# A recurrent and attention block on eight cores: x tile 0 loaded first, the decay's preparation on Pool, near rows gathered in another order

## The edit

The load of x tile 0 is the first of the SyncE queue, then come the parameters and both first weight parts. ScalarE splits tile 0 before the two weight parts, and its table load and small parameter work move. The series for the decay moves from VectorE to Pool (26 steps instead of 17, with the reciprocal left on VectorE at tile 4). The identity's load waits for x tile 4. The first product on each unit waits for the high part of its weights only. The warm-up has 14 rounds instead of 24. Pool gathers the two high copies as soon as the high part of the tile is made, and the low copy when the low part is.

```diff
--- before.py
+++ after.py
@@ -198,10 +198,10 @@
     PARAMS[_name] = _at
     _at += _w
 N_PARAMS = _at
-WARM_UP = 24
+WARM_UP = 14
 FILL = 7
 FIRST = 2 * P
-PREP_STEPS = 17
+PREP_STEPS = 26
 
 
 def build(nc, x_d, x_own_d, par_d, rows_d, alibi_d, eye_d, w_d, wg_d, out_d):
@@ -350,7 +350,7 @@
         part_loaded = [sem(f"part_loaded{s}") for s in range(2)]
         part_hi_made, part_lo_made = sem("part_hi_made"), sem("part_lo_made")
         alibi_made = sem("alibi_made")
-        zeroed, prep_act, prep_dve = sem("zeroed"), sem("prep_act"), sem("prep_dve")
+        zeroed, prep_act, prep_done = sem("zeroed"), sem("prep_act"), sem("prep_done")
         row_made, x_tok_made = sem("row_made"), sem("x_tok_made")
         x_hi_made, x_lo_made, squared, summed, stat_mm, dev_made, rstd_made = (
             sem("x_hi_made"), sem("x_lo_made"), sem("squared"), sem("summed"), sem("stat_mm"), sem("dev_made"),
@@ -449,13 +449,14 @@
             def rest(s):
                 sync.dma_start(raw_of(s)[:, FIRST:UC], w_d[W_ROW[s]][:, FIRST:UC]).then_inc(w_loaded[RAW_SLOT[s]], 16)
 
-            sync.dma_start(par[:], par_d).then_inc(par_loaded, 16)
             for k in range(KD):
                 if k >= XS:
                     sync.wait_ge(x_lo_made, k - XS + 1)
                     sync.wait_ge(squared, k - XS + 1)
-                if k < 2:
-                    first_part(k)
+                if k == 1:
+                    sync.dma_start(par[:], par_d).then_inc(par_loaded, 16)
+                    first_part(0)
+                    first_part(1)
                 if k == 2:
                     rest(0)
                     rest(1)
@@ -471,18 +472,62 @@
         def _(pool):
             def mix(j):
 
-                pool.wait_ge(uc_lo_made, max(tile for tile, _, _ in NEAR[j]) + 1)
+                last = max(tile for tile, _, _ in NEAR[j])
+                pool.wait_ge(uc_hi_made, last + 1)
                 if j:
                     pool.wait_ge(unit_done, done("gate", max(i for i in NEAR if i < j)))
-                for third, part in enumerate((0, 1, 0)):
+                for third, part in ((0, 0), (2, 0), (1, 1)):
+                    if part:
+                        pool.wait_ge(uc_lo_made, last + 1)
                     row = third * STACK
                     for tile, first, n in NEAR[j]:
                         pool.dma_start(rd(mix_hl[row:row + n, 0, :]), rd(uc_hl[first:first + n, tile % 3, part, :]))\
                             .then_inc(mix_made, 16)
                         row += n
 
+            def prepare():
+
+                count = [0]
+
+                def chain(ins):
+                    count[0] += 1
+                    ins.then_inc(prep_done, 1)
+                    pool.wait_ge(prep_done, count[0])
+
+                def times(out, x, y):
+                    chain(nc.gpsimd.tensor_tensor(out, x, y, ALU.mult))
+
+                def scaled_by(out, x, c):
+                    chain(nc.gpsimd.tensor_scalar(out, x, c, None, ALU.mult))
+
+                def plus(out, x, c):
+                    chain(nc.gpsimd.tensor_scalar(out, x, c, None, ALU.add))
+
+                s, e, s2, poly = [sp[:, i, :] for i in range(4)]
+                pool.wait_ge(par_loaded, 16)
+                scaled_by(half_b[:], col("b_rg", 0, 2 * KR), 0.5)
+                pool.wait_ge(prep_act, 2)
+                plus(s, e, 2.0)
+                count[0] += 1
+                pool.wait_ge(prep_done, count[0])
+                times(s, e, s2)
+                times(s2, s, s)
+                scaled_by(poly, s2, 1.0 / 17)
+                for m in (15, 13, 11, 9, 7, 5, 3):
+                    plus(poly, poly, 1.0 / m)
+                    times(poly, poly, s2)
+                plus(poly, poly, 1.0)
+                times(poly, poly, s)
+                scaled_by(poly, poly, 4.0)
+                chain(nc.gpsimd.tensor_scalar(s2, col("lam", 0, KR), -2.0, 0.0, ALU.mult, ALU.max))
+                chain(nc.gpsimd.tensor_tensor(sp2[:], poly, s2, ALU.add))
+                scaled_by(s, sp2[:], -2.0)
+                assert count[0] == PREP_STEPS
+
             nc.gpsimd.memset(ones[:], 1.0).then_inc(zeroed, 1)
             nc.gpsimd.memset(u_raw[:, 0:TAPS - 1], 0.0).then_inc(zeroed, 1)
+            prepare()
+            pool.wait_ge(x_loaded[4], 16)
             pool.dma_start(eye[:], eye_d).then_inc(eye_loaded, 16)
 
             for j in sorted(NEAR)[:-1]:
@@ -538,8 +583,8 @@
                             pe.wait_ge(x_lo_made, k + 1)
                         for s in range(2):
                             n = U["u", s]
-                            if i == 0 and k == 0:
-                                pe.wait_ge(part_lo_made, s + 1)
+                            if k == 0 and i < 2:
+                                pe.wait_ge(part_lo_made if i else part_hi_made, s + 1)
                             if i == 0 and k * P == FIRST:
                                 split_ready(n)
                             w, x = ((hi_of(n), x_hi), (lo_of(n), x_hi), (hi_of(n), x_lo))[i]
@@ -1093,22 +1138,26 @@
                     act.wait_ge(f_made, b - 1)
                 fn(f_sg[:, b % 2, :], ps[:, 2 + b % 2, 0:2 * P], ACT.Silu, scale=norm[:, 1:2]).then_inc(sg_made, 1)
 
+            act.wait_ge(zeroed, 1)
+            fn(table[:], ones[:, 0:1], ACT.Exp).then_inc(table_set, 1)
             act.wait_ge(par_loaded, 16)
-            lam = col("lam", 0, KR)
-            fn(sp[:, 0, :], lam, ACT.Abs).then_inc(prep_act, 1)
-            act.wait_ge(prep_act, 1)
-            fn(sp[:, 1, :], sp[:, 0, :], ACT.Exp, scale=-1.0).then_inc(prep_act, 1)
             for k in range(KD):
-                if k < 2:
-                    part_hi(k)
+                if k == 1:
+                    part_hi(0)
+                    part_hi(1)
+                    x_own_in(0)
                 if k == 2:
                     rest_hi(0)
                     rest_hi(1)
                 x_in(k)
                 if k == 2:
                     x_own_in(1)
-                if k != 1:
+                if k >= 2:
                     x_own_in(k)
+                if k == 3:
+                    fn(sp[:, 0, :], col("lam", 0, KR), ACT.Abs).then_inc(prep_act, 1)
+                    act.wait_ge(prep_act, 1)
+                    fn(sp[:, 1, :], sp[:, 0, :], ACT.Exp, scale=-1.0).then_inc(prep_act, 1)
             split[0] = 2
             act.wait_ge(zeroed, 1)
             fn(table[:], ones[:, 0:1], ACT.Sqrt).then_inc(table_set, 1)
@@ -1118,7 +1167,7 @@
             rstd_rows()
             for s in range(KR):
                 if s == 2:
-                    act.wait_ge(prep_dve, PREP_STEPS)
+                    act.wait_ge(prep_done, PREP_STEPS)
                 step(s)
 
             rate(KR - 2)
@@ -1237,33 +1286,6 @@
                     dve.wait_ge(summed, k - 1)
                 tt(acc[:], acc[:], sq[:, k % SQ, :], ALU.add).then_inc(summed, 1)
 
-            def prepare():
-
-
-                count = [0]
-
-                def chain(ins):
-                    count[0] += 1
-                    ins.then_inc(prep_dve, 1)
-                    dve.wait_ge(prep_dve, count[0])
-
-                s, e, s2, poly = [sp[:, i, :] for i in range(4)]
-                dve.wait_ge(par_loaded, 16)
-                chain(ts(half_b[:], col("b_rg", 0, 2 * KR), 0.5, None, ALU.mult))
-                dve.wait_ge(prep_act, 2)
-                chain(ts(s, e, 2.0, None, ALU.add))
-                chain(nc.vector.reciprocal(s2, s))
-                chain(tt(s, e, s2, ALU.mult))
-                chain(tt(s2, s, s, ALU.mult))
-                chain(ts(poly, s2, 1.0 / 17, None, ALU.mult))
-                for m in (15, 13, 11, 9, 7, 5, 3):
-                    chain(stt(poly, poly, 1.0 / m, s2, ALU.add, ALU.mult))
-                chain(stt(poly, poly, 1.0, s, ALU.add, ALU.mult))
-                chain(ts(s2, col("lam", 0, KR), -2.0, 0.0, ALU.mult, ALU.max))
-                chain(stt(sp2[:], poly, 4.0, s2, ALU.mult, ALU.add))
-                chain(ts(s, sp2[:], -2.0, None, ALU.mult))
-                assert count[0] == PREP_STEPS
-
             def inverses():
                 n = KEY_T + 1
                 dve.wait_ge(dev_made, 1)
@@ -1422,10 +1444,13 @@
                 stt(f_in[:, b % 2, :], ps[:, 2 + b % 2, 2 * P:4 * P], norm[:, 1:2], f_sg[:, b % 2, :], ALU.mult, ALU.mult)\
                     .then_inc(f_made, 1)
 
-            prepare()
             for k in range(KD):
-                if k < 2:
-                    part_lo(k)
+                if k == 0:
+                    part_lo(0)
+                    part_lo(1)
+                if k == 4:
+                    dve.wait_ge(prep_done, 2)
+                    nc.vector.reciprocal(sp[:, 2, :], sp[:, 0, :]).then_inc(prep_done, 1)
                 if k == 2:
                     rest_lo(0)
                     rest_lo(1)
```

## The program it belongs to

```python
u = conv_general_dilated(u, conv_w, padding=[(3, 0)], feature_group_count=1280) + conv_b
ub = u.reshape(B, S, 16, 80)                       # 16 blocks of 80 channels
r = sigmoid(einsum("bsnc,ncd->bsnd", ub, w_rg) + b_rg)
i = sigmoid(einsum("bsnc,ncd->bsnd", ub, w_ig) + b_ig)
log_a = -8.0 * r * softplus(-lru_lambda)
a = exp(log_a)
b = sqrt(-expm1(2.0 * log_a)) * (i * u)
h = associative_scan((a, b))                       # h[t] = a[t] * h[t-1] + b[t]
```

## Baseline

| what | value |
|---|---|
| median of 3 runs (lowest, highest) | 412.82 us (411.63, 413.02) |
| profiled execution, its own time | 412.83 us |
| its span on the slowest core (core 5) | 410.7 us |
| spans of cores 0 to 7 | 408.6, 403.8, 408.7, 404.0, 403.9, 410.7, 408.9, 402.9 us |
| granted TensorE clock, core 5 and core 7 | 0.985, 0.998 |
| core 5: ScalarE begins the high part of x tile 0 | at 8.64 us |
| core 5: TensorE, first products of x tiles 3 and 4 | at 21.32 and 24.08 us |
| core 5: VectorE makes the low part of tile 1 (`uc_hl`), the last that gate 0 needs | at 57.11 us, 1.22 us long |
| TensorE's pause before gate 0 on cores 0, 1, 5, 7 | 2.07, 1.31, 1.80, 0.75 us |
| TensorE, VectorE, ScalarE, Pool busy | 95%, 84%, 73%, 8% |

### One profiled run, no edit

One profiled execution on the slowest core, in us unless ns is written; L12 is line 12 of the kernel. 1 busy time (PEld: TensorE's weight loads), 2 busy tenths in 40 slices (PEclk: granted clock), 3 DMA queues, 4 the chain that ended last, 5 costly groups with the idle time before them and its releaser, 6 DMA issues.

```text
span 410.7 us, 4943 instructions; the slowest of 8 cores (402.9 to 410.7 us)
## 1 busy us (share of the span) xinstructions
PE 390.4 (95%) x1788; PEld 302.9 (74%) x1788; DVE 345.9 (84%) x386; ACT 300.3 (73%) x382; POOL 33.0 (8%) x46
## 2 busy tenths in 40 slices
PE   7899998999999999999989899899979999999993
PEld 7688986878877887878656655677768888887772
DVE  3698898887989798888966899999999999878893
ACT  3796457768677776777489789595889777767673
POOL 1000010002100010002380024010000000000000
PEclk9899998999999999999999999999989999999998
DMA  7883516215433233414888499699999999999951
GB/s 186 241 294 112 154 23 222 77 67 152 115 102 109 72 110 109 154 39 125 260 264 286 125 275 348 171 308 330 337 331 320 336 340 342 320 308 350 336 213 51
DMA packets 30616, 86.37 MB, mean 210 GB/s; under 512 B 3200, under 2 KB 10112, under 8 KB 30464
## 3 DMA queue, kind: packets, MB, share of 16 engines
q1 hardware_dynamic: 28976, 80.81, 61.0%
q0 software_dynamic: 1616, 5.24, 4.8%
HBM read 83.16 MB, written 0.52 MB: 204 GB/s over the span
## 4 chain that ended last, share of the span: by engine, by line
PE 30%; DVE 26%; ACT 18%; DMA 18%; issue 7%; SPq 0%; DVEq 0%; ACTq 0%
DMA f_raw<-w_units 9%; DVE uc L1288 8%; DMA xl_f<-w_units 7%; PE ps L547 6%; PE ps L615 5%; PE ps L617 5%; PE ps L616 5%; DVE g_i L1314 4%; DVE w_lo L1211 3%; ACT w_hi L927 3%; PE ps L561 3%; DVE u_raw L1281 3%; ACT L1001 2%; ACT uc L961 2%; DVE g_i L1303 2%
## 5 line engine op out<-in xcount | busy, mean ns | idle before, releaser
L1211 DVE TENSOR_TENSOR w_lo<-w_raw,w_hi 128x1024 fp32r<-128x1024 f32 (+1 forms) x48 | 53.0, 1115 | 7.7 <-ACT w_hi L927 7.5
L927 ACT ACTIVATE w_hi<-w_raw 128x1024 fp32r<-128x1024 f32 (+1 forms) x48 | 45.3, 961 | 13.6 <-PE ps L561 6.5
L1288 DVE SCALAR_TENSOR_TENSOR uc<-u_raw,par,uc 128x1024 f32<-128x1024 f32 x30 | 38.8, 1293 | 3.1 <-ACT uc L961 2.4
L561 PE MATMUL ps<-x_hi,w_hi 128*128 128x512 f32 x128 | 40.1, 394 | 0.0
L561 PE MATMUL ps<-x_hi,w_lo 128*128 128x512 f32 x128 | 39.8, 392 | 0.0
L561 PE MATMUL ps<-x_lo,w_hi 128*128 128x512 f32 x128 | 39.8, 392 | 0.0
L561 PEld LDWEIGHTS ps<-x_hi,w_hi 128*128 128x128 f32 x128 | 23.8, 188 | 5.7 <-DVE w_lo L1211 0.6
L561 PEld LDWEIGHTS ps<-x_lo,w_hi 128*128 128x128 f32 x128 | 24.1, 188 | 5.4
L561 PEld LDWEIGHTS ps<-x_hi,w_lo 128*128 128x128 f32 x128 | 24.1, 188 | 5.3
L961 ACT ACTIVATE uc<-u_raw,par 128x1024 f32<-128x1024 f32 x10 | 12.5, 1247 | 20.3 <-DVE u_raw L1281 20.1
L480 POOL DMA_DIRECT2D mix_hl<-uc_hl x24 | 11.6, 490 | 187.1 <-DVE uc_hl L1293 167.3
(11 more groups left out here) (272 smaller groups left out, 1020.2 us busy)
## 6 DMA issues: line engine op xcount, KB each, us to landing
w_raw<-w_units SPq DMA_DIRECT2D x48, 512.0 KB, 5.3
f_raw<-w_units SPq DMA_DIRECT2D x31, 512.0 KB, 18.8
xl_f<-w_units SPq DMA_DIRECT2D x28, 512.0 KB, 18.5
x_f<-w_units SPq DMA_DIRECT2D x21, 512.0 KB, 18.6
b_raw<-w_units SPq DMA_DIRECT2D x9, 512.0 KB, 7.0
x_raw<-x_t SPq DMA_DIRECT2D x8, 512.0 KB, 8.4
w_raw<-w_gates SPq DMA_DIRECT2D x10, 256.0 KB, 2.8
mix_hl<-uc_hl POOLq DMA_DIRECT2D x12, 128.0 KB, 3.8
```

What stands on the lines that cost most here:

```text
L561: last = mm(ps[:, b, :], w[:, c], x[:, k, b * 512:(b + 1) * 512], start=(k == 0 and i == 0), stop=(k == KD - 1 and i == 2))
L927: fn(shaped(hi_of(n)[:, c], n), raw_of(n), ACT.Copy).then_inc(w_hi_made, 1)
L1211: tt(shaped(lo_of(n)[:, c], n), raw_of(n), shaped(rd(hi_of(n)[:, c]), n), ALU.subtract).then_inc(w_lo_made, 1)
L1288: stt(uc[:, s % 3, :], u_raw[:, k:k + W], col("conv_w", k * KR + s), uc[:, s % 3, :], ALU.mult, ALU.add)\
```

## On the chip

The edit cost 4.9% of the run time.

| | before | after |
|---|---|---|
| median, runs side by side | 412.89 us | 432.53 us |
| ratio to before | | 1.0488 (95% interval 1.0464 to 1.0512) |
| slowest span of the profiled execution | 410.7 us | 430.6 us |
| spans of cores 0 to 7, profiled | see above | 424.2, 425.1, 429.1, 427.8, 427.8, 430.6, 430.5, 428.0 us |
| mean granted clock, lowest and highest core | 0.985, 0.998 | 0.913, 0.920 |

A forecast was written before the change was run, and what follows sets the result against it. TensorE's waits at the start and gate 0 were to shrink: gather 3 us, with the start 3.2 us. With DMA engines 0.99 busy from 340 to 380 us and other cores losing less, 2 us were kept: 412.8 - 2 = 410.8 us, range 407.5 to 413.6.

The forecast's parts named there:

- The step that failed: Decay series on Pool: its 26 small steps are needed only at the third step, past 60 us, and cost nothing.
- A term that was never sized: Time of the decay's 26 small steps on Pool: taken to cost nothing, with no length given per step.
- The rival that was named: At the start, pauses behind 14 warm-up rounds and before tile 2 leave TensorE at half clock into tile 3: 414.5 us; slower 0.15.
- The gather before the first gate: Gate 0: earlier high-part gathers return 1 to 1.5 us of pause and most of 1.8 us low clock, 3 us.
- The start, a second step that failed: First x tiles: products run about 1 us earlier, but tile 2 still lands at 16.39 us, so only 0.2 us is kept.

## Afterwards

### Why the prediction was wrong

The forecast was 410.8 us, 0.5% faster; the kernel took 432.5 us, 4.9% slower.

**The cause of the outcome.** The load of the 128 by 128 identity had moved behind the decay's series in Pool's program. The series ran from 20.3 to 38.1 us, the identity was issued at 38.4 and had landed by 41, and TensorE stood 3.8 to 4.8 us on all eight cores before the product that makes the norm's rows. It restarted at half the clock (a granted 0.50 on the slowest core), and then six of the cores had 0.81 from 51 to 213 us; the other two had it for as long, from about 225 us. With that one load put ahead of the series the same kernel took 410.25 us (ratio to before 0.9942), and with the identity alone made late in the kernel before it took 432.3 us (ratio 1.0490). By starts of the same product on one core, 7.5 us went with the pause and slow restart, 17.1 us in the stretch at 0.81, and 5.0 us came back later.

**The step that failed.** "The decay's 26 small steps on Pool are needed only at the third step, past 60 us; they cost nothing." The part on the decay is right: with the identity ahead, the series ended at 41.7 us and nothing waited for it. The step looked only at who reads the series and not at what stands behind it on its engine. The diff showed it: the identity's load followed `prepare()` directly. The identity's reader was in the profile as well, a VectorE instruction at 37.63 us in the kernel before.

**A term that was never sized.** No row of the kernel before has such a small operation on Pool, and the forecast gave the 26 steps no length. They took about 1.1 us each while VectorE was busy and 0.20 to 0.27 us once it was idle, 18 us in all. The Trainium skill (GPSIMD Engine Reference, section 1, Specifications) says that Pool shares its SBUF interfaces with VectorE and meets contention when VectorE has two SBUF inputs; this trace agrees, with 1.09 us beside VectorE's two-input subtractions and 0.24 us after them. At the 0.31 us from step to step seen beside an idle VectorE, the 25 steps left at 20.3 us would have ended near 28 us, the identity would have landed near 31 us (2.6 us after its issue, as here), and VectorE asks for it at about 35 us (an estimate from those rows). By this estimate nobody would have waited: the placement hurt because each step took more than three times as long.

**The rival that was named.** It was that pauses behind the shorter warm-up and ahead of x tile 2 would leave TensorE at half clock into x tile 3, at 414.5 us. Pauses did come, of 1.6 us behind the warm-up and of 1.0 and 0.5 us ahead of tiles 2 and 3 on the slowest core, with the granted clock at 1.00 from 10 to 36 us there, and they cost nothing beyond themselves. A long stretch at 0.81 was not among the rivals, though it holds 17.1 of the 24.6 us lost up to the last projection.

**The gather before the first gate.** Pool collects rows by DMA ahead of the first gate's products, and TensorE waited for them. The forecast expected 3 us back there from issuing the high parts earlier, and 2 us at the end. The mechanism was right: with the new order no core paused before that gate, and the granted clock over its products was 1.00 on three cores looked at, where it had been 0.69 on the slowest core. The end did not follow from it: with the gather alone the kernel took 411.64 us, ratio 0.9987 (0.9959 to 1.0014). The sum had been read off one core, whose pause was 1.80 us; the others had 0.75 to 2.07 us, and waits in later stages of their own. Which of these took the gain was not isolated.

**The start, a second step that failed.** The forecast kept 0.2 us of the head start, since x tile 2 would again land at 16.39 us on the slowest core and hold up tile 3. On that core it landed at 13.84 us, and TensorE began tile 3 at 18.56 us instead of 21.32. The 16.39 us was that core's own: the other seven had tile 2 at 13.7 to 15.0 us before the change and all eight had it at 13.5 to 14.6 us after it. The price of an earlier start was missing from the sum as well. With the new start alone, and the identity ahead of the series, the kernel took 414.98 us, 0.9% slower than before. On core 5 TensorE was ready for the first gate 1.3 us earlier (62.5 instead of 63.9 us) and the gathers were issued 1.0 us earlier, but they ran closer to weight loads, landed in 6.8 us instead of 4.0, and the pause before that gate, 0.8 to 2.1 us over the cores before, grew to 3.3 to 5.0 us. Both parts together, with the identity in time, took 409.8 us by the six executions of ten that kept their clock. So the terms don't add: by medians of one session the start costs 2.7 us without the new gather (412.25 to 414.98) and gains 1.8 with it (411.64 to 409.8). The forecast of 410.8 us would have fitted the change with the identity's load left where nothing holds it up, but by luck: its terms would not have.

**What stays open.** Why the clock goes to 0.81 after this pause and not after another. The cores go in pairs of neighbours: a pair either has this stretch on both cores or on neither. Pauses of 3.3 to 5.0 us before the first gate brought it on no core (0 of 20 pairs, counted over all executions). In the changed kernel 42 of 44 pairs fell to it. With the identity alone made late, fewer did: 13 of 24 with pauses of 4.0 to 4.3 us, and 12 of 40 when it was held back by less, on another chip. The length of the pause does not decide it: with the identity late, cores 0 and 1 paused 4.3 and 4.0 us and kept 1.00, while the other six fell after 4.0 to 4.1. The share of fallen pairs goes with how close together the cores restart in the one profiled execution of each kernel, each core by its own span: within 0.9 us in the changed kernel, 1.4 us with the identity held back most, 1.8 us with it held back less, and 3.5 us before the first gate. That many cores restarting at once matters would fit this, but no run here varied it by itself. Nor is the pause the only way in: with the identity in time 5 of 40 pairs still fell. The Trainium skill (TensorE: Matmul & The Clock Gate, part 1, on the peak-current limiter) tells of a third state at 13/16 of the clock, brought on by dense products on three or more cores of a die, for the whole die. The level agrees (0.81 against 13/16 = 0.8125). The reach and the condition do not: cores fell in pairs, with cores 0 and 1 at 1.00 while 2 and 3 of the same die stood at 0.81, and in 27 executions of the kernel before, with eight cores dense, none of 108 pairs fell. One other execution of that kernel took 422.8 us; its clocks are not known.

### What to carry to other kernels

When work moves to another engine, read what stands behind it in that engine's program, DMA issues above all, and who waits for those; the reader of the moved result is only half of the question. Time small operations on the new engine in the presence of its neighbours before counting steps: here the same step took 0.24 or 1.1 us. Read a landing time on all cores before calling it fixed: here one core's 16.39 us was 1.4 us behind every other. And a pause that all cores share must be priced with what TensorE's clock does afterwards: 4.8 us of waiting became 20 us.

### What the hardware showed that was not expected

- A granted clock of 0.81, neither of the two levels, for about 162 us wherever it began: from 51 to 213 us on core 5 with TensorE never idle, and from about 225 to 386 us on cores 0 and 1, after pauses of their own of 1.86 and 1.17 us. On core 5 it ended, and 1.00 came back, within one series of equal products and without a pause.
- It comes to pairs of neighbouring cores, in every execution here to both or to neither.
- Most of Pool's operations on 128 by 10 elements took 1.01 to 1.21 us beside VectorE's two-input work, and 0.20 to 0.27 us without it (core 5 of the changed kernel).
- Three gathers of 128 KB took 2.6, 4.0 or 6.8 us to land on core 5, with the first weight load of 512 KB issued 1.8, 0.9 or 0.5 us after the first of them. No run varied this gap alone.
